# A ring of ten weight slots instead of nine, an expert loop of five instead of three, and two slots loaded between the last dense weights

## The chip, the cores and the metric

The kernel runs on one core of a Trainium2 chip. The metric is the device time of one execution in microseconds (us), the median over runs. One MB here is 10^6 bytes where a rate is meant; a slot of the ring holds 2048 KB, that is 2.097 MB.

## The reference

One decoder layer for 256 tokens of width 1024, all in float32. The part that matters here is the last one, a mixture of experts over 32 experts, and what comes just ahead of it:

```python
h = h + merged @ w_out[l]
h = h + cross_attention(rmsnorm(h, norm_cross_w[l]), rmsnorm(mem, norm_mem_w[l]), w_cq[l], w_ckv[l], w_co[l])
h = h + moe_ffn(rmsnorm(h, norm_ffn_w[l]), ...)      # router: top 4 of 32 experts a token
return rmsnorm(h, final_norm_w)

for e in range(N_EXPERTS):                            # inside moe_ffn
    g, up = jnp.split(t @ w_gu[e] + b_gu[e], 2, axis=-1)          # w_gu[e]: 1024 x 2048
    g = jnp.minimum(g, 7.0); up = jnp.clip(up, -7.0, 7.0)
    y = y + gate[:, e:e+1] * (((up + 1.0) * (g * jax.nn.sigmoid(1.702 * g))) @ w_dn[e] + b_dn[e])   # 1024 x 1024
```

## The kernel before

**Dense part.** The projections are cut into dense tiles of 512 rows x 512 columns of weights (1024 KB), `TD` in all, in the order of `ORDER_OF_TILES`. SyncE (SP) loads tile t into `raw[t % 2]`, once `lo_done` says that the tile before the last has been split. ScalarE makes `w_hi` from it (L1007), VectorE `w_lo` (L1368, which counts `lo_done`), and TensorE uses both (L509, `pe_tiles` counts its tiles). The last four dense tiles are those of `w_co`.

**Router.** After the last dense tile TensorE, VectorE and ScalarE compute the router's scores, the four experts of each token and the place of each token in its expert's list (`pos4`; `gate4` holds the weights by which results are combined). With at most 64 tokens an expert one round of the 32 experts is enough.

**Experts.** An expert has six tiles of weights of 2 MB: four of gate and up (`w_gu`, TensorE L848, 3.5 us each) and two of down (`w_dn`, L858). They are loaded in the order in which they are used into a ring of slots: tile m goes into slot m % `RING`, and `RING` is 9. The order of tiles is gate-up of expert 0 (tiles 0 to 3), gate-up of expert 1 (4 to 7), down of expert 0 (8, 9), gate-up of expert 2, down of expert 1, and so on to tile 191. TensorE counts `moe_tiles` after each tile, and SP's `refill` waits for that count before it loads the next tile into the same slot. The loop (`Fori`) of each engine holds three experts a turn (`UNROLL`), ten turns; two experts stand outside it, so the last tiles and the final norm come after the loop. In a turn the engines also gather an expert's tokens, clamp, activate and transpose (`gg`, `gs`, `uu`, `aa`, `xg`, `xe`, `ae`), and add the result to `h` (`oex`, `back`).

**SP is one queue, in program order.** A wait in it holds everything behind it. Slots 0 and 1 are loaded between dense weights. After all dense weights come, in this order and each behind a wait for the memory that the slot lies in: slots 2, 3, 4, 6, 5, 7, 8, then `fw` (the final norm's weights, 512 KB), then the loop. All of SP's transfers go through one DMA queue.

**Memory.** Slots lie where the dense part's tensors were: at 32, 48, 0, 92 and 64 KB of the arena and in four buffers of dense weights. The 16 KB from 16 KB on hold the loop's small tiles.

Of the kernel before, what the change touches and what calls it, by code (L numbers as in the profile page):

```python
# [7 lines left out]
P = 128  # L8
# [10 lines left out]
D = 1024  # L19
# [21 lines left out]

TK, TN = 4, 512
RAW, HL = 2, 3
RING = 9
UNROLL = 3

# [120 lines left out]
def layer(nc, A, out):  # L169

    ctx = ExitStack()
    with ctx:
# [3 lines left out]
        def place(name, shape, dt=F32, at=None):  # L176
            size = int(np.prod(shape[1:])) * (2 if dt == BF16 else 4)
            where = top[0] if at is None else at
            t = nc.alloc_sbuf_tensor_at(name, shape, dt, offset=where)
            if at is None:  # L180
                top[0] += -(-size // 32) * 32
            return t
# [12 lines left out]
            w_lo.append(weights(f"w_lo{i}", F32R))  # L195
        h = place("h", [P, NT, D])
        ident = place("ident", [P, P])
        upto = place("upto", [P, P])
        before = place("before", [P, P])
        ones = place("ones", [P, P])  # L200
        before_b = place("before_b", [P, P], BF16)
        ones_b = place("ones_b", [P, P], BF16)
        iota = place("iota", [P, 2 * SLOTS])
        pick = place("pick", [P, ROUNDS * NE])
        halves = place("halves", [P, P])
        vecs = place("vecs", [P, NV])
        rows = place("rows", [P, NR])
        stat = place("stat", [P, 64])
        dts = place("dts", [P, NT, SH])
        a_t = place("a_t", [P, NT, SH])  # L210
        acum = place("acum", [P, NT, SH])
        ddt = place("ddt", [P, SH])
        tmp_at = top[0]
        tmp32 = place("tmp32", [P, 6, NT * SH])
        hits = place("hits", [P, NT, TOPK, NE], at=tmp_at)
# [4 lines left out]
        def overlay(start):  # L220

            cursor = [arena + start]

            def put(name, shape, dt=F32):
                t = place(name, shape, dt, at=cursor[0])
                cursor[0] += -(-int(np.prod(shape[1:])) * (2 if dt == BF16 else 4) // 32) * 32
                assert cursor[0] <= nc.sbuf_usable_end, (name, cursor[0])
                return t
            return put, cursor
# [51 lines left out]
        cpt = [put(f"cpt{i}", [P, NT, T]) for i in range(2)]  # L281

        ring_at = [arena + at * KB for at in (32, 48, 0, 92, 64)]
        ring_at += [weights_at[held] for held in ("raw0", "w_hi0", "w_hi1", "w_hi2")]
        assert len(ring_at) == RING
        ring = [place(f"ring{i}", [P, 4 * D], at=at) for i, at in enumerate(ring_at)]
        put, cur = overlay(80 * KB)
        fw = put("fw", [P, D])
        put, cur = overlay(16 * KB)
        xe = put("xe", [P, KD, SLOTS])  # L290
        ae = put("ae", [P, KD, SLOTS])
        gg = put("gg", [P, TN])
        gs = put("gs", [P, TN])
        uu = put("uu", [P, TN])
        aa = put("aa", [P, TN])
        oex = put("oex", [P, TN])
        back = put("back", [P, T])
        gate4 = put("gate4", [P, NT, ROUNDS * NE])
        assert cur[0] <= arena + 32 * KB
        put, cur = overlay(108 * KB)  # L300
        bst = put("bst", [P, 3 * TN])
        put, cur = overlay(122 * KB)
        pos4 = put("pos4", [P, NT, ROUNDS * NE])
        sel = put("sel", [P, NT, SLOTS])
        selg = put("selg", [P, NT, P])
        bsg = put("bsg", [P, P], F32R)
        bsd = put("bsd", [P, P], F32R)
        logit = put("logit", [P, NT, NE])
        mask = put("mask", [P, NT, NE], BF16)
        gate = put("gate", [P, NT, NE])  # L310
        top8 = put("top8", [P, NT, 8])
        idx8 = put("idx8", [P, NT, 8], U32)
        last_pass = put("last_pass", [P, 1], I32)
        put, cur = overlay(116 * KB)
        btab = put("btab", [P, 3 * TN], F32R)
        assert cur[0] <= arena + 122 * KB
        put, cur = overlay(84 * KB)
        u2t = put("u2t", [P, KD, T])
        put, cur = overlay(84 * KB)
        xg = put("xg", [P, TN])  # L320
        put, cur = overlay(28 * KB)
        by_expert = put("by_expert", [P, NT, P])
        put, cur = overlay(108 * KB)
        u2 = put("u2", [P, NT, D])
# [68 lines left out]
        def _(sp):  # L393
# [6 lines left out]
            def load_gu(slot, expert, k):  # L400

                sp.dma_start(ring[slot][:, :], w_gu[expert, k, :, :]).then_inc(S(f"ring{slot}_loaded"), 16)
# [5 lines left out]
            for t, (n, i) in enumerate(ORDER_OF_TILES):  # L408
                kind, _, w, row, col, tiles = BLOCKS[n]
                dst = raw[t % RAW]  # L410
                if t >= RAW:
                    sp.wait_ge(S("lo_done"), t - RAW + 1)
                loaded = S(f"raw{t % RAW}_loaded")
                if kind == "kvdt":
                    r = TK * P * i
                    sp.dma_start(dst[:, :, 0:2 * KVD], w_slice(w, r, C_K, 2 * KVD)).then_inc(loaded, 16)
                    sp.dma_start(dst[:, :, 2 * KVD:2 * KVD + SH], w_slice(w, r, C_DT, SH)).then_inc(loaded, 16)
                else:
                    sp.dma_start(dst[:, :, :], w_slice(w, row + TK * P * i, col)).then_inc(loaded, 16)
                if t == LAST_TILE["o", 1]:  # L420
                    wait_read(sp, "gate", (1, 1))
                    load_gu(0, 0, 0)
                if t == LAST_TILE["cv", 0]:
                    sp.wait_ge(S("merged_hi"), KD // 2)
                    sp.wait_ge(S("mem_hi"), KD // 2)
                    load_gu(1, 0, 1)

            def load_tile(m):

# [6 lines left out]
                    else:  # L436
                        load_dn(m % RING, nth, r - GU_TILES)

            sp.wait_ge(S("pe_tiles"), LAST_TILE["cq", 1] + 1)
            load_tile(2)  # L440
            sp.wait_ge(S("pe_tiles"), LAST_TILE["cv", 1] + 1)
            load_tile(3)
            sp.wait_ge(S("cprobs_made"), CH)
            load_tile(4)
            sp.wait_ge(S("pe_tiles"), TD - 2)
# [4 lines left out]
            load_tile(7)  # L450
            sp.wait_ge(S("pe_tiles"), TD)
            load_tile(8)
            sp.dma_start(fw[:, :], A["final_norm_w"].to_broadcast([P, D])).then_inc(S("fw_loaded"), 16)

            sp.wait_ge(S("rounds_made"), 1)
            end = sp.value_load(last_pass[0:1, 0:1], min_val=PASSES[0], max_val=PASSES[-1])
# [23 lines left out]
            for part in range(2):  # L480
                cols = slice(2 * D * part, 2 * D * part + 2 * D)
                sp.dma_start(ring[j % RING][:, cols], w_dn[experts[1], DN_TILES - 1, :, cols]
                             ).then_inc(S(f"last_half{part}_loaded"), 16)
            for c in range(NT):
                sp.wait_ge(S("out_rows"), c + 1)
                sp.dma_start(out[0, c * P:(c + 1) * P, :], h[:, c, :]).then_inc(S("stored"), 16)
# [5 lines left out]
        def _(pe):  # L492
# [408 lines left out]
            def turn_acts(nth, first=False):  # L901

                pe.wait_ge(S("act_made"), nth)
                if not first:
                    pe.wait_ge(S("ae_made"), nth - 1)
                for j in range(TK):
                    res = tr(bank[3][:, j * P:(j + 1) * P], aa[:, j::TK], ident[:, :])  # L907
                res.then_inc(S("acts_turned"), 1)

            def turn_back(nth, first=False):  # L910
# [88 lines left out]
        def _(act):  # L999
# [298 lines left out]
            def silu_gate(nth):  # L1298

                act.wait_ge(S("gate_clamped"), nth)  # L1300
                A_(gs[:, :], gg[:, :], ACT.Silu, scale=ALPHA).then_inc(S("gate_silu"), 1)  # L1301

            def move_acts(nth):

# [43 lines left out]
            A_(stat[:, 49:50], ident[:, 0:1], ACT.Sqrt)  # L1348
            for c in range(NT):
                act.wait_ge(S("tokens_done"), c + 1)  # L1350
                A_(ring[c][:, 0:D], h[:, c, :], ACT.Square, accum_out=stat[:, 52 + c:53 + c]).then_inc(S("out_ms"), 1)
                act.wait_ge(S("out_var"), c + 1)
                A_(stat[:, 54 + c:55 + c], stat[:, 54 + c:55 + c], ACT.Sqrt).then_inc(S("out_sd"), 1)

# [2 lines left out]
        def _(dve):  # L1357
# [45 lines left out]
            def stage(what, arg):  # L1403
# [228 lines left out]
                elif what == "router":  # L1632
# [4 lines left out]
                    for c in range(NT):  # L1637
                        if c == 1:
# [12 lines left out]
                                     ).then_inc(S("mask_made"), 1)  # L1651
                    V.tensor_scalar(stat[:, 44:46], top8[:, :, 0:1].rearrange("p c o -> p (c o)"), -1.0, None, ALU.mult
                                    ).then_inc(S("top_made"), 1)

                    use.full(5)
                    place_ = bank[5][:, 0:2 * NE].rearrange("p (c e) -> p c e", c=NT)
# [216 lines left out]
            def activate(tiles, nth):  # L1873

                wait_tiles(dve, tiles)
                V.tensor_scalar(gg[:, :], bank[0][:, :], LIMIT, None, ALU.min).then_inc(S("gate_clamped"), 1)  # L1876
                V.tensor_scalar(uu[:, :], bank[1][:, :], LIMIT, -LIMIT, ALU.min, ALU.max).then_inc(S("up_clamped"), 1)
                dve.wait_ge(S("up_clamped"), nth)
                dve.wait_ge(S("gate_silu"), nth)
                V.scalar_tensor_tensor(aa[:, :], uu[:, :], 1.0, gs[:, :], ALU.add, ALU.mult).then_inc(S("act_made"), 1)  # L1880

            def add_tokens(nth, c):

# [65 lines left out]
        def _(pool):  # L1949
# [29 lines left out]
            ch.wait()  # L1979
            ch.done(G.tensor_copy(dist[:, T:T + P], dist[:, P:T]))  # L1980
            for k in range(P // NE):
                ch.done(G.affine_select(out=pick[:, :], in_=pick[:, :], compare_op=ALU.not_equal, fill=1.0,
                                        base=-NE * k, pattern=[[0, ROUNDS], [-1, NE]], channel_multiplier=1))
                ch.wait()
            G.tensor_copy(cur_small[:, :], ident[:, 0:1]).then_inc(S("consts_made"), 1)
# [45 lines left out]
                pool.wait_ge(S("bias_split"), 2 * i + 3)  # L2031
            def pick_bias(to, idx, sem):

                column = idx if isinstance(idx, int) else pool.snap(pool.to_reg(idx), min_val=0, max_val=NE * ROUNDS - 1)
                G.tensor_tensor(to[:, :], halves[:, :], pick[:, bass.ds(column, 1)].to_broadcast([P, P]), ALU.mult  # L2035
                                ).then_inc(S(sem), 1)

# [51 lines left out]
```

## Time and profile before

| | us |
|---|---|
| median of 3 runs (1411.8 to 1412.65) | 1412.23 |
| the profiled execution, its own time | 1411.39 |
| its span, first to last instruction | 1409.0 |
| TensorE busy (share of the span) | 1335.0 (95%) |
| VectorE, ScalarE, GpSimd busy | 536.1, 379.6, 61.8 |
| chain that ended last: TensorE, DMA | 64%, 28% |

A matmul's busy time is modelled from a pipeline, so a busy TensorE is not yet one at its peak; the granted clock was full (mean 0.996) over the span. The DMA row of the page gives the busy share of the 16 DMA engines and what they moved, in 40 slices of 35.2 us.

### The profile page before, as it was taken

Reading aid. Unit: us, or ns where it says so; the run is one execution under the profiler, and the core shown is the slowest. Engines: PE = TensorE matmul, PEld = TensorE weight load, DVE = VectorE, ACT = ScalarE, POOL = GpSimd, SP = SyncE. Lnnn points to the kernel's source line nnn. Section 1 sums busy time; section 2 is a strip of 40 time slices with the busy share of each in tenths; the row PEclk is TensorE's granted clock in tenths of the full one; section 3 lists DMA queues with packets and bytes.
Section 4 is the critical chain, followed back from the end, with each engine's and each line's share of the span. In section 5 each row is a group of like instructions: output and inputs, shape, how many; then the busy total and the mean of one; then the engine's idle time right before and its main releaser. Section 6 shows DMA issues by size and latency. Waiting matters only on the chain.

```text
span 1409.0 us, 18161 instructions
## 1 busy us (share of the span) xinstructions
PE 1335.0 (95%) x7084; PEld 716.5 (51%) x7084; DVE 536.1 (38%) x973; ACT 379.6 (27%) x566; POOL 61.8 (4%) x124
## 2 busy tenths in 40 slices
PE   6999999999998999999999999999999999999996
PEld 6899988778897633333333333333333333333332
DVE  4778879777554412122222212122121221212212
ACT  5676677564454401001001100010000100001001
POOL 2000000001400000000000000000000000000000
PEclk9999999999999999999999999999999999999999
DMA  6543545536754899999999999999999999999995
GB/s 203 185 135 120 186 173 180 210 139 205 277 208 187 344 420 427 428 428 428 428 428 429 427 429 427 429 428 428 428 427 428 427 429 428 428 428 428 428 429 225
DMA packets 66873, 481.55 MB, mean 342 GB/s; under 512 B 5904, under 2 KB 7088, under 8 KB 42000
## 3 DMA queue, kind: packets, MB, share of 16 engines
q1 hardware_dynamic: 64704, 473.74, 82.3%
q0 software_dynamic: 2128, 7.24, 1.5%
q8 instruction: 29, 0.48, 0.1%
q14 instruction: 12, 0.10, 0.0%
HBM read 479.88 MB, written 1.08 MB: 341 GB/s over the span
## 4 chain that ended last, share of the span: by engine, by line
PE 64%; DMA 28%; DVE 4%; ACT 3%; issue 1%; SPq 0%; DVEq 0%; ACTq 0%
DMA ring<-in_w_dn 27%; PE bank L509 22%; PE bank L848 19%; PE bank L858 8%; PE bank L927 3%; PE bank L871 3%; DMA raw<-in_w_in 1%; PE bank L907 1%; PE bank L889 1%; DVE conv L1796 1%; PE bank L880 1%; ACT w_hi L1007 1%; DVE w_lo L1368 1%; PE bank L636 1%; PE bank L689 1%
## 5 line engine op out<-in xcount | busy, mean ns | idle before, releaser
L848 PE MATMUL bank<-ring,xe 128*64 128x512 f32 x2048 | 446.5, 594 | 1.0 <-DVE xe L1894 0.9
L848 PEld LDWEIGHTS bank<-ring,xe 128*64 128x64 f32 x2048 | 144.4, 137 | 298.4 <-issue 282.6
L858 PE MATMUL bank<-ring,ae 128*64 128x512 f32 x1008 | 227.2, 596 | 34.5 <-DMA ring<-in_w_dn 34.5
L1888 DVE TENSOR_TENSOR h<-bank,h 128x512 f32<-128x512 f32 x124 | 79.9, 687 | 260.7 <-PE bank L927 260.7
L1368 DVE TENSOR_TENSOR w_lo<-raw,w_hi 128x2048 fp32r<-128x2048 f32 (+1 forms) x66 | 152.5, 2314 | 54.9 <-ACT w_hi L1007 54.6
L509 PE MATMUL bank<-xta,w_hi 128*128 128x256 f32 x912 | 169.0, 286 | 0.3 <-issue 0.3
L858 PEld LDWEIGHTS bank<-ring,ae 128*64 128x64 f32 x1008 | 72.8, 137 | 186.7 <-issue 146.4
L1876 DVE TENSOR_SCALAR gg<-bank 128x512 f32<-128x512 f32 x32 | 22.1, 692 | 376.6 <-PE bank L848 376.6
L1301 ACT ACTIVATE gs<-gg 128x512 f32<-128x512 f32 x32 | 20.2, 630 | 457.9 <-DVE gg L1876 457.9
L509 PEld LDWEIGHTS bank<-xta,w_hi 128*128 128x128 f32 x912 | 140.8, 189 | 4.6 <-issue 3.4
L1007 ACT ACTIVATE w_hi<-raw 128x2048 fp32r<-128x2048 f32 (+1 forms) x66 | 124.7, 1894 | 58.9 <-DMA raw<-in_w_gate 18.3
L509 PE MATMUL bank<-xta,w_lo 128*128 128x256 f32 x456 | 128.7, 282 | 0.0
L509 PEld LDWEIGHTS bank<-xta,w_lo 128*128 128x128 f32 x456 | 85.6, 188 | 0.0
L1320 ACT ACTIVATE oex<-bank 128x512 f32<-128x512 f32 x32 | 19.1, 597 | 220.5 <-PE bank L858 213.9
L927 PE MATMUL bank<-oex,back 64*128 64x512 f32 x248 | 70.0, 640 | 3.7 <-DVE h L1888 0.7
L871 PE MATMUL bank<-u,sel 128*64 128x512 f32 x256 | 61.9, 604 | 0.1
L509 PE MATMUL bank<-w_hi,xtb 128*128 128x512 f32 x192 | 61.5, 401 | 0.0
L2035 POOL TENSOR_TENSOR bsg<-halves,pick 128x128 fp32r<-128x128 f32 x32 | 12.8, 399 | 930.1 <-PE bank L889 930.1
L1894 DVE TENSOR_TENSOR xe<-bank,vecs 128x512 f32<-128x512 f32 x32 | 22.1, 692 | 70.0 <-PE bank L880 70.0
L509 PE MATMUL bank<-w_hi,xta 128*128 128x512 f32 (+1 forms) x160 | 47.0, 377 | 0.0
L509 PE MATMUL bank<-w_hi,xts 128*128 128x512 f32 x128 | 42.9, 418 | 3.4 <-DVE conv L1796 3.4
L509 PEld LDWEIGHTS bank<-w_hi,xtb 128*128 128x128 f32 x192 | 35.7, 189 | 8.6 <-issue 0.5
(305 smaller groups left out, 1240.7 us busy)
## 6 DMA issues: line engine op xcount, KB each, us to landing
ring<-in_w_gu SPq DMA_DIRECT2D x128, 2048.0 KB, 35.1
ring<-in_w_dn SPq DMA_DIRECT2D x63, 2048.0 KB, 36.6
raw<-in_w_in SPq DMA_DIRECT2D x24, 1024.0 KB, 5.0
raw<-in_w_ssm_o SPq DMA_DIRECT2D x8, 1024.0 KB, 5.0
raw<-in_w_gate SPq DMA_DIRECT2D x8, 1024.0 KB, 5.1
raw<-in_w_ckv SPq DMA_DIRECT2D x8, 1024.0 KB, 5.0
gm<-decay_rows POOLq DMA_DIRECT2D x8, 512.0 KB, 4.4
raw<-in_w_attn_o SPq DMA_DIRECT2D x4, 1024.0 KB, 6.8
```

What stands on the lines that cost most here:

```text
L509: res = mm(outp, a, b, start=first and n == 0 and j == 0, stop=last and n == len(pairs) - 1 and j == 2, skip_group_check=True)
L848: res = mm(bank[b][SLOTS * n:SLOTS * n + SLOTS, :], xe[:, 2 * k + kk, :], w[:, at:at + TN], start=False, stop=k == GU_TILES - 1 and kk == ...
L858: res = mm(bank[2][SLOTS * n:SLOTS * n + SLOTS, :], ae[:, 4 * q + kk, :], ring[m % RING][:, cols], start=False, stop=q == DN_TILES - 1 and ...
L871: res = mm(bank[4][SLOTS * n:SLOTS * n + SLOTS, :], sel[:, c, :], u2[:, c, TN * n:TN * n + TN], start=c == 0, stop=c == 1, skip_group_chec ...
L927: res = mm(bank[6 + n][:, :], back[r, c * P:(c + 1) * P], oex[r, :], start=True, stop=True)
L1007: return A_(hi, src, ACT.Copy)
L1301: A_(gs[:, :], gg[:, :], ACT.Silu, scale=ALPHA).then_inc(S("gate_silu"), 1)
L1320: A_(oex[:, :], bank[2][:, :], ACT.Copy).then_inc(S("oex_made"), 1)
L1368: V.tensor_tensor(w_lo[t % HL][:, :, 0:width], raw[t % RAW][:, :, 0:width], w_hi[t % HL][:, :, 0:width].bitcast(F32), ALU.subtract).then_i ...
L1876: V.tensor_scalar(gg[:, :], bank[0][:, :], LIMIT, None, ALU.min).then_inc(S("gate_clamped"), 1)
L1888: res = V.tensor_tensor(h[:, c, cols], bank[6 + n][:, :], h[:, c, cols], ALU.add)
L1894: V.tensor_tensor(xe[:, :, :].rearrange("p (n j) s -> p j n s", n=2), bank[4][:, :].rearrange("p (j n s) -> p j n s", n=2, s=SLOTS), ffn_s ...
```

## The change

`RING` goes from 9 to 10 and `UNROLL` from 3 to 5, so a turn of the loop has 30 tiles and each slot again meets a fixed place in it; the loop takes six turns instead of ten. The tenth slot lies at 16 KB of the arena. The small tiles that were there move to 80 KB and 122 KB and onto constants and router tensors that are dead by then; two of them disappear, as `Silu` writes over its input `gg` and the product over `uu`. The columns of `pos4`, `gate4` and `pick` grow from 128 to 136, since a turn may name experts past the last; VectorE fills the new ones with two memsets in the router. Slots 2 and 3 are loaded between the last dense weights, tile 9 goes where `fw` was loaded, and `fw` is loaded after the last expert tile, into slot 2.

```diff
-RING = 9
-UNROLL = 3
+RING = 10
+UNROLL = 5
+COLS = 136
...
-        ring_at += [weights_at[held] for held in ("raw0", "w_hi0", "w_hi1", "w_hi2")]
+        ring_at += [weights_at[held] for held in ("raw0", "w_hi0", "w_hi1", "w_hi2")] + [arena + 16 * KB]
...
+        fw = place("fw", [P, D], at=ring_at[2])
         put, cur = overlay(80 * KB)
-        fw = put("fw", [P, D])
-        put, cur = overlay(16 * KB)
         xe = put("xe", [P, KD, SLOTS])
...
                     load_gu(1, 0, 1)
+                if t == TD - 3:
+                    sp.wait_ge(S("pe_tiles"), LAST_TILE["cq", 1] + 1)
+                    load_gu(2, 0, 2)
+                if t == TD - 2:
+                    sp.wait_ge(S("pe_tiles"), LAST_TILE["cv", 1] + 1)
+                    load_gu(3, 0, 3)
...
-            sp.wait_ge(S("pe_tiles"), LAST_TILE["cq", 1] + 1)
-            load_tile(2)
-            sp.wait_ge(S("pe_tiles"), LAST_TILE["cv", 1] + 1)
-            load_tile(3)
             sp.wait_ge(S("cprobs_made"), CH)
             load_tile(4)
...
             load_tile(8)
-            sp.dma_start(fw[:, :], A["final_norm_w"].to_broadcast([P, D])).then_inc(S("fw_loaded"), 16)
+            load_tile(9)
...
+            wait_tiles(sp, end * (UNROLL * TILES) + 3)
+            sp.dma_start(fw[:, :], A["final_norm_w"].to_broadcast([P, D])).then_inc(S("fw_loaded"), 16)
             for c in range(NT):
                 sp.wait_ge(S("out_rows"), c + 1)
...
-                A_(gs[:, :], gg[:, :], ACT.Silu, scale=ALPHA).then_inc(S("gate_silu"), 1)
+                A_(gg[:, :], gg[:, :], ACT.Silu, scale=ALPHA).then_inc(S("gate_silu"), 1)
...
+                    ch.done(V.memset(pos4[:, :, ROUNDS * NE:COLS], MASKED))
+                    ch.done(V.memset(gate4[:, :, ROUNDS * NE:COLS], 0.0))
...
-                V.scalar_tensor_tensor(aa[:, :], uu[:, :], 1.0, gs[:, :], ALU.add, ALU.mult).then_inc(S("act_made"), 1)
+                V.scalar_tensor_tensor(uu[:, :], uu[:, :], 1.0, gg[:, :], ALU.add, ALU.mult).then_inc(S("act_made"), 1)
```

**SP's queue at the end of the dense part, before.** `raw_49` and `raw_50` are the two buffers of dense weights, `ring_121` to `ring_129` are slots 0 to 8.

```order
L419 DMA raw_49<-in_w_co 128x4x512 [waits lo_done]
L419 DMA raw_50<-in_w_co 128x4x512 [waits lo_done]
L419 DMA raw_49<-in_w_co 128x4x512 [waits lo_done]
L419 DMA raw_50<-in_w_co 128x4x512 [waits lo_done]
L402 DMA ring_123<-in_w_gu 128x4096 [waits pe_tiles]
L402 DMA ring_124<-in_w_gu 128x4096 [waits pe_tiles]
L402 DMA ring_125<-in_w_gu 128x4096 [waits cprobs_made]
L402 DMA ring_127<-in_w_gu 128x4096 [waits pe_tiles]
L402 DMA ring_126<-in_w_gu 128x4096 [waits lo_done]
L402 DMA ring_128<-in_w_gu 128x4096 [waits pe_tiles]
L406 DMA ring_129<-in_w_dn 128x4096 [waits pe_tiles]
L453 DMA fw<-in_final_norm_w 128x1024
```

The same place after the change, where `ring_128` to `ring_137` are slots 0 to 9.

```order
L418 DMA raw_49<-in_w_co 128x4x512 [waits lo_done]
L418 DMA raw_50<-in_w_co 128x4x512 [waits lo_done]
L401 DMA ring_130<-in_w_gu 128x4096 [waits pe_tiles]
L418 DMA raw_49<-in_w_co 128x4x512 [waits lo_done]
L401 DMA ring_131<-in_w_gu 128x4096 [waits pe_tiles]
L418 DMA raw_50<-in_w_co 128x4x512 [waits lo_done]
L401 DMA ring_132<-in_w_gu 128x4096 [waits cprobs_made]
L401 DMA ring_134<-in_w_gu 128x4096 [waits pe_tiles]
L401 DMA ring_133<-in_w_gu 128x4096 [waits lo_done]
L401 DMA ring_135<-in_w_gu 128x4096 [waits pe_tiles]
L405 DMA ring_136<-in_w_dn 128x4096 [waits pe_tiles]
L405 DMA ring_137<-in_w_dn 128x4096
```

Slot 2 now stands ahead of the last but one dense load and slot 3 ahead of the last one; a tenth slot takes the place of `fw`.

**VectorE in the router, after.** Before, the same rows stand without the two memsets.

```order
L1655 TENSOR_SCALAR stat<-top_78 128x2
L1657 MEMSET pos_146 128x2x8
L1658 MEMSET gate_70 128x2x8
L1663 SCALAR_TENSOR_TENSOR logit<-bank,mask 128x64 [waits mask_made,bank5_full]
L1665 TENSOR_SCALAR pos_146<-logit 128x2x32 [waits dve_own]
```

The two memsets were added between the row that negates the top scores and the row that waits for the count of tokens in bank 5.

## Rows read from the trace of the kernel before

**Rows 1.** The page: span, and GB/s moved in 40 slices of the span

```profile
span 1409.0 us, 18161 instructions
...
GB/s 203 185 135 120 186 173 180 210 139 205 277 208 187 344 420 427 428 428 428 428 428 429 427 429 427 429 428 428 428 427 428 427 429 428 428 428 428 428 429 225
```

**Rows 2.** Busy time by stage: PE, PEld, DVE, ACT, POOL; clock, DMA share, GB/s

```profile
700.00:1000.00 300.00, 288.10 (x1320) 102.26 (x1316) 62.87 (x123) 28.70 (x51) 7.56 (x20) 1.00 1.01 428
```

**Rows 3.** Waits of PE, 500 to 1400 us: us in total, times, longest

```profile
PE bank L858 <- DMA ring<-in_w_dn: 34.5, 39, 1.2
```

**Rows 4.** Timeline of PE: gate-up matmuls of successive experts, early and late

```profile
561.44 13.95 PE L848 MATMUL bank<-ring,xe 128*64 128x512 f32 x64
...
588.61 13.95 PE L848 MATMUL bank<-ring,xe 128*64 128x512 f32 x64
...
1245.52 13.95 PE L848 MATMUL bank<-ring,xe 128*64 128x512 f32 x64
...
1274.93 13.95 PE L848 MATMUL bank<-ring,xe 128*64 128x512 f32 x64
```

**Rows 5.** The chain that ended last: start, us, what

```profile
1285.63 38.05 DMA ring<-in_w_dn
...
1344.45 37.99 DMA ring<-in_w_dn
...
1382.49 3.65 PE bank L858 x16
...
1399.63 0.11 DVE h L1931
```

**Rows 6.** SP's queue at the end of the dense part: start, us, issues

```profile
425.95 20.09 SPq L419 DMA_DIRECT2D raw<-in_w_co  x3
...
446.46 1.30 SPq L402 DMA_DIRECT2D ring<-in_w_gu  x3
...
464.11 5.95 SPq L402 DMA_DIRECT2D ring<-in_w_gu  x3
...
476.65 0.33 SPq L406 DMA_DIRECT2D ring<-in_w_dn  x1
...
477.02 0.43 SPq L453 DMA_DIRECT2D fw<-in_final_norm_w  x1
...
491.22 0.35 SPq L406 DMA_DIRECT2D ring<-in_w_dn  x1
```

**Rows 7.** KB, us to landing, of the issues at 445.67, 476.65, 477.02, 491.22 us

```profile
raw<-in_w_co SPq DMA_DIRECT2D x1, 1024.0 KB, 5.6
...
ring<-in_w_dn SPq DMA_DIRECT2D x1, 2048.0 KB, 9.8
...
fw<-in_final_norm_w SPq DMA_DIRECT2D x1, 512.0 KB, 10.7
...
ring<-in_w_dn SPq DMA_DIRECT2D x1, 2048.0 KB, 7.8
```

**Rows 8.** DMA's busy tenths, 484 to 496 us, slices of 0.3 us

```profile
DMA  8969479997000000000000000009926399799999
```

**Rows 9.** Timeline of PE, 484 to 548 us: the first expert's gate-up

```profile
487.36 13.95 PE L848 MATMUL bank<-ring,xe 128*64 128x512 f32 x64
```

**Rows 10.** Timeline of ACT, 440 to 462 us, first and last of it

```profile
445.17 1.09 ACT L1279 ACTIVATE cv<-bank 128x512 f32<-128x512 f32 x2 [1.85 <-PE bank L509]
...
459.00 1.91 ACT L1007 ACTIVATE w_hi<-raw 128x2048 fp32r<-128x2048 f32 x1
```

**Rows 11.** Timeline of DVE in the router, and a memset there

```profile
482.24 0.22 DVE L1658 SCALAR_TENSOR_TENSOR logit<-bank,mask 128x64 f32<-128x64 f32 x1 [0.23 <-PE bank L771]
...
484.25 0.06 DVE L1862 MEMSET tmp<- 128x1 f32 x1
```

**Rows 12.** DMA queues: instruction packets of the span; all packets, 700 to 888 us

```profile
q8 instruction: 29, 0.48, 0.1%
...
DMA packets 5523, 80.48 MB, mean 428 GB/s; under 512 B 611, under 2 KB 611, under 8 KB 611
q1 hardware_dynamic: 5523, 80.48, 100.6%
```

More of the change, by code:

```diff
@@ L197, in layer @@
         ident = place("ident", [P, P])
+        upto_at = top[0]
         upto = place("upto", [P, P])
@@ L203, in layer @@
         iota = place("iota", [P, 2 * SLOTS])
-        pick = place("pick", [P, ROUNDS * NE])
+        pick = place("pick", [P, COLS])
         halves = place("halves", [P, P])
@@ L208, in layer @@
         stat = place("stat", [P, 64])
+        gate4 = place("gate4", [P, NT, COLS], at=upto_at)
+        dts_at = top[0]
         dts = place("dts", [P, NT, SH])
@@ L212, in layer @@
         ddt = place("ddt", [P, SH])
+        logit = place("logit", [P, NT, NE], at=dts_at)
+        gate = place("gate", [P, NT, NE], at=dts_at + 256)
+        mask = place("mask", [P, NT, NE], BF16, at=dts_at + 512)
+        top8 = place("top8", [P, NT, 8], at=dts_at + 640)
+        idx8 = place("idx8", [P, NT, 8], U32, at=dts_at + 704)
+        last_pass = place("last_pass", [P, 1], I32, at=dts_at + 768)
         tmp_at = top[0]
@@ L292, in layer @@
         gg = put("gg", [P, TN])
-        gs = put("gs", [P, TN])
         uu = put("uu", [P, TN])
-        aa = put("aa", [P, TN])
         oex = put("oex", [P, TN])
-        back = put("back", [P, T])
-        gate4 = put("gate4", [P, NT, ROUNDS * NE])
-        assert cur[0] <= arena + 32 * KB
+        xg = put("xg", [P, TN])
+        assert cur[0] <= arena + 92 * KB
         put, cur = overlay(108 * KB)
@@ L302, in layer @@
         put, cur = overlay(122 * KB)
-        pos4 = put("pos4", [P, NT, ROUNDS * NE])
+        pos4 = put("pos4", [P, NT, COLS])
         sel = put("sel", [P, NT, SLOTS])
@@ L307, in layer @@
         bsd = put("bsd", [P, P], F32R)
[L308 to L313, printed above, removed]
+        back = put("back", [P, T])
         put, cur = overlay(116 * KB)
@@ L318, in layer @@
         u2t = put("u2t", [P, KD, T])
-        put, cur = overlay(84 * KB)
-        xg = put("xg", [P, TN])
-        put, cur = overlay(28 * KB)
+        put, cur = overlay(82 * KB)
         by_expert = put("by_expert", [P, NT, P])
@@ L906, in turn_acts @@
                 for j in range(TK):
-                    res = tr(bank[3][:, j * P:(j + 1) * P], aa[:, j::TK], ident[:, :])
+                    res = tr(bank[3][:, j * P:(j + 1) * P], uu[:, j::TK], ident[:, :])
                 res.then_inc(S("acts_turned"), 1)
@@ L1350, in _ @@
                 act.wait_ge(S("tokens_done"), c + 1)
-                A_(ring[c][:, 0:D], h[:, c, :], ACT.Square, accum_out=stat[:, 52 + c:53 + c]).then_inc(S("out_ms"), 1)
+                A_(ring[4 + c][:, 0:D], h[:, c, :], ACT.Square, accum_out=stat[:, 52 + c:53 + c]).then_inc(S("out_ms"), 1)
                 act.wait_ge(S("out_var"), c + 1)
@@ L1981, in _ @@
             for k in range(P // NE):
-                ch.done(G.affine_select(out=pick[:, :], in_=pick[:, :], compare_op=ALU.not_equal, fill=1.0,
+                ch.done(G.affine_select(out=pick[:, 0:ROUNDS * NE], in_=pick[:, 0:ROUNDS * NE],
+                                        compare_op=ALU.not_equal, fill=1.0,
                                         base=-NE * k, pattern=[[0, ROUNDS], [-1, NE]], channel_multiplier=1))
@@ L2032, in pick_bias @@
             def pick_bias(to, idx, sem):
-                column = idx if isinstance(idx, int) else pool.snap(pool.to_reg(idx), min_val=0, max_val=NE * ROUNDS - 1)
+                column = idx if isinstance(idx, int) else pool.snap(pool.to_reg(idx), min_val=0, max_val=COLS - 1)
                 G.tensor_tensor(to[:, :], halves[:, :], pick[:, bass.ds(column, 1)].to_broadcast([P, P]), ALU.mult
```

## The prediction

> **What bounds the kernel now.** I read the page's slices first. The DMA engines move 120 to 277 GB/s in the first 13 slices, 344 and 420 in the next two, and then 427 to 429 in every slice but the last [rows 1]. The table by stage says the same of 700 to 1000 us: DMA share 1.01 at 428 GB/s, TensorE 288.10 us busy out of 300 [rows 2]. So from about 500 us on two things are near their limit, and the waits and the timeline say which one leads. TensorE waits only for down weights, 34.5 us in 39 waits [rows 3]. Early in the loop it takes an expert every 588.61 - 561.44 = 27.17 us without such waits; late it takes one every 1274.93 - 1245.52 = 29.41 us [rows 4]. The chain that ended last gives the same period from the DMA's side: two links start at 1285.63 and 1344.45, 58.82 us apart for two experts, that is twelve tiles, or 4.90 us a tile; 2.097 MB in 4.90 us is 428 GB/s [rows 5]. So TensorE alone would need 27.2 us an expert, the weights 29.4, and the wait is what TensorE has gained on them. From issue to landing a load takes 38.0 us [rows 5], 7.8 tiles: the queue always has seven loads behind the current one, so the stream is bound by its rate and not by how soon a slot is free.
>
> The end follows from one landing. The last wait for weights ends at 1382.45 (1344.45 + 37.99); the 26.6 us behind it to 1409.0 are matmuls, the combining and the final norm.
>
> So the question is: how many bytes does the stream have to move from the point where it becomes continuous? For that I read SP's queue and the landings at the end of the dense part [rows 6, 7]. Slots 2, 3 and 4 are issued from 446.46 on, 6, 5 and 7 between 464.11 and 470.06, slot 8 at 476.65, `fw` at 477.02. Slot 8 lands at 476.65 + 9.8 = 486.45, `fw` at 477.02 + 10.7 = 487.7. Now all nine slots are full. The first gate-up begins at 487.36 and takes 13.95 us for four tiles [rows 9], so tile 0 is used up at 490.85, and the first refill (tile 9) is issued at 491.22 and lands 7.8 us later, at 499.0. Between, the DMA engines stand still for seventeen slices of 0.3 us, 5.1 us [rows 8]. From there on the stream never stops.
>
> **The tenth slot: -4.9 us.** In the changed kernel tile 9 takes `fw`'s place in the queue. It needs no wait of its own and lands one tile time behind slot 8, at 486.45 + 4.90 = 491.35. The first refill is tile 10 instead of tile 9. It is still issued at 491.22, since it waits for tile 0 to be used up, and with nothing ahead would land 7.8 us later at 499.0, which asks that the queue be empty by 499.0 - 4.9 = 494.1. It is, by 2.7 us. So at 499.0 tile 10 has landed where before it was tile 9, and every later tile lands one tile time earlier, 4.90 us. The place is the 5.1 us in which the engines stood still. I take 4.90 whole: the work it fills is idle now, and what follows it starts at the same time.
>
> Does TensorE let the end move by as much? The stream's lead makes it wait later and less: 34.5 - 4.9 = 29.6 us of waits should remain, in about 34 waits instead of 39 (an expert has two and loses 2.2 us). As the waits stay above zero, the last landing still sets the end: 1382.45 becomes 1377.55, with the same 26.6 us behind it.
>
> **Slots 2 and 3 earlier: 0.** Slot 2 is issued behind the dense load of 425.95 [rows 6]. Slot 3 waits for the tile that ends at about 445.15 (ScalarE moves its result at 445.17 [rows 10]) and lands at about 445.2 + 7.8 = 453.0. The last dense load follows it in the one queue; it is issued at 445.67 as before, since the split that it waits for ends then, but lands at 453.0 + 2.45 = 455.4 instead of 445.67 + 5.6 = 451.3 [rows 7]. ScalarE starts on it at 459.00 [rows 10], so 3.6 us are left; without that cover the delay would go straight into the router. The slot behind, 4, then lands at 460.3, but slot 6 is issued at 464.11 because its memory is free only then, so the engines stand still for some five us there instead of at 430 to 445, and slots 6, 5, 7, 8 and 9 land one behind the other as above. What is loaded early is given back in that wait. It would be worth something only if the fill reached past 494.1.
>
> **`fw` at the end: 0.** Before, its 0.52 MB (1.2 us) moved inside the pause. Now it is the last load: tile 191 lands two tiles after 1377.55, at 1387.4, `fw` at 1388.6. VectorE waits for it ahead of its last additions, which start at 1399.63 now [rows 5] and at 1394.7 then: 6.1 us of cover.
>
> **Two memsets: 0 to 0.1.** A memset takes 0.06 us, and the row behind them waits 0.23 us for TensorE's count now [rows 11]. If that cover were gone, 0.12 us would delay tile 0's end and the whole stream. I take 0.
>
> **In place and moved small tiles: 0.** `Silu` and the product write over their inputs; no instruction is added, and the next clamp on VectorE comes behind both anyway. TensorE transposes `uu` long before it is written again.
>
> **The longer loop: 0.** Four turns fewer. At the change of turn TensorE shows nothing: 588.61 begins turn two and stands exactly one body behind 561.44 [rows 4]. So there is nothing to save. What a longer body could cost is a rival below.
>
> **Sum.** 1411.39 (the profiled execution) - 4.90 = 1406.5. The median of the runs is 0.84 above that execution, so I forecast 1412.23 - 4.9 = **1407.3 us**, 0.35% faster.
>
> **Rivals.**
> *Part of the tile (0.06).* If the fill ran later than 494.1, each us of it would be lost. For it: the slot 9 load is the fifth in a row behind the wait of 464.11. Against: that row of loads exists today but for its last, and its landing is measured. If the early slots disturbed the order by up to 4 us, 1.3 would be lost: about 1408.6; up to 1410.
>
> *More than one tile (0.04).* If early slots were bytes saved as well, the stream would be two or three tiles ahead: 1402 or 1397. Against: the stream restarts when tile 0 is used up, whatever lies ready.
>
> *No change (0.05).* The stream's rate is worth as much as the slot. It moves 183 tiles after the pause in some 896 us; a rate lower by 0.55% eats 4.9 us, 1412.2. Slots move to other addresses. Against: nine slots at quite different addresses give 427 to 429 in every slice [rows 1].
>
> *Slower: the loop's code is fetched anew at each turn (0.05).* The mechanism: TensorE's body grows from three experts to five, and if it no longer stays where the code is held, each jump back waits for a fetch. The trace now: 29 instruction packets in the whole span, and from 700 to 888 us, longer than two turns of three experts, all 5523 packets are the weights' [rows 12]; the body of three stays. A body of five is not in the trace. Bounds of a fetch: nothing, or a load with an empty queue, 7.8 us, of which 4.9 are bytes, so 2.9 to 7.8. Six turns have five jumps back: 14.5 to 39 us of TensorE. The 29.6 us of waits that remain absorb that first. So with 2.9 nothing is seen, and with 7.8 the end is 39 - 29.6 = 9.4 us later against 4.9 gained, 4.5 us slower: 1416.7. It decides from 34.5 / 5 = 6.9 us a jump. It would need both the miss and nearly the upper bound, hence the small chance.
>
> The Trainium skill (Runtime: NRT & Kernel Launch, Instruction fetch mechanics) has such a rule: a taken jump whose target is outside the two pages held forces a fetch before execution goes on. The same section gives TensorE 128 KiB and other engines 32 KiB, and by that size the larger body stays, so the rule leaves the sum at -4.9. For the body of three the trace agrees with that size: no packet but the weights' shows over two turns.
>
> **How the numbers follow.** The forecast's own case has 0.80, with a range of its own of 1406.3 to 1408.5 (the runs of before spread over 0.85 us, and 0.1% of rate is 0.9 us). Leaving 0.2 out, the range takes in most of the partial case: 1406.1 to 1409.9. About 0.2%, 2.8 us, is what a measurement of this kernel can tell from no change, so below 1409.4 counts as faster: 0.80 + 0.04 + half of 0.06 = 0.87; same 0.03 + 0.05 = 0.08; slower 0.05.
>
> **What would show it.** Right: no pause, or one under 3 us, between 487 and 493 us in the DMA row; the first refill still issued at 491.2; PE's waits for down weights near 29.6 us; the last wait ending near 1377.6; issue to landing near 43 us (38.0 + 4.9); GB/s unchanged at 428. Wrong: ScalarE waiting for the last dense load after 459.0 and the first gate-up later than 487.4; instruction packets between 700 and 1300 us and gaps on PE at every fifth expert; a rate under 426; a wait of VectorE for `fw` near the end.

## The result and the profile after

The change makes the kernel faster by 14.1 us: the median goes from 1412.01 us (four runs, 1410.12 to 1412.65) to 1397.89 us (1397.23 to 1398.78); ratio 0.9901, 95% interval 0.9889 to 0.9912. I had forecast 1407.3, in a range of 1406.1 to 1409.9. The profiled execution took 1397.88 us with a span of 1396.0.

The page after: the span, and GB/s in 40 slices (of 34.9 us) of the span [rows 1].

```profile
span 1396.0 us, 18059 instructions
...
GB/s 194 183 149 122 180 183 165 228 124 218 285 211 223 349 397 430 431 429 430 432 431 433 430 431 431 430 433 431 432 431 430 432 430 433 430 432 430 431 431 243
```

The first thing to see is a number that I had said would not move: where the slices read 427 to 429, they now read 429 to 433. The table by stage, the same stretch as [rows 2], says it too, and TensorE, which waits less, is busier in it (294.77 us of 300 against 288.10).

```profile
700.00:1000.00 300.00, 294.77 (x1359) 105.70 (x1355) 64.83 (x126) 30.48 (x54) 8.31 (x22) 1.00 1.01 431
```

The chain that ended last, after (start, us, what), as [rows 5]:

```profile
1153.14 41.01 DMA ring<-in_w_dn
...
1211.45 41.05 DMA ring<-in_w_dn
...
1269.83 41.12 DMA ring<-in_w_dn
...
1328.26 41.24 DMA ring<-in_w_dn
...
1369.55 3.65 PE bank L861 x16
...
1386.68 0.11 DVE h L1936
```

Two experts take (1328.26 - 1153.14) / 3 = 58.37 us, 4.864 us a tile. Before it was 58.80 (between links at 1168.06 and 1344.45, three apart), 4.900 a tile. The last wait ends at 1369.50 instead of 1382.45, and the tail behind it is 26.5 us, as it was.

SP's queue after, at places of [rows 6] (start, us, issues), and then the KB and us to landing of two of them, the last dense load of 444.14 and the first refill of 489.55:

```profile
443.60 0.34 SPq L401 DMA_DIRECT2D ring<-in_w_gu  x1
444.14 0.37 SPq L418 DMA_DIRECT2D raw<-in_w_co  x1
...
474.99 0.80 SPq L405 DMA_DIRECT2D ring<-in_w_dn  x2
489.55 10.62 SPq L401 DMA_DIRECT2D ring<-in_w_gu  x4
```

```profile
raw<-in_w_co SPq DMA_DIRECT2D x1, 1024.0 KB, 9.9
...
ring<-in_w_gu SPq DMA_DIRECT2D x1, 2048.0 KB, 7.7
```

DMA's busy tenths after, 484 to 496 us, slices of 0.3 us, beside [rows 8]:

```profile
DMA  9999899889989992120006999139899998989898
```

The pause of 5.1 us has shrunk to three empty slices with three nearly empty ones ahead of them, 1.8 us: the tenth slot's load stands in place of `fw` and fills most of it, as forecast. The first refill, now tile 10, is issued at 489.55, where tile 9's was at 491.22.

So the 12.95 us by which the last wait ends earlier (1382.45 to 1369.50) split into three terms: one tile more at the restart, 4.9; 180 tiles (10 to 189) at 4.864 instead of 4.900, 6.5; and a restart 1.67 us earlier. The sum is 13.1. I had only the first.

### The profile page after: what moved, and what is told of

The parts are those of the page before. It is cut to its first block, busy times and chain, and to the rows that moved or that the text cites. A ratio compares the mean times of both kernels' runs of the same rounds, so it can differ in the third digit from the quotient of the medians.

```text
span 1396.0 us, 18059 instructions
## 1 busy us (share of the span) xinstructions
PE 1329.3 (95%) x7084; PEld 713.4 (51%) x7084; DVE 537.5 (39%) x975; ACT 379.3 (27%) x566; POOL 62.7 (4%) x124
## 4 chain that ended last, share of the span: by engine, by line
PE 64%; DMA 27%; DVE 5%; ACT 3%; issue 1%; SPq 0%; DVEq 0%; ACTq 0%
DMA ring<-in_w_dn 23%; PE bank L851 20%; PE bank L512 18%; PE bank L861 10%; PE bank L930 4%; PE bank L874 3%; DVE w_lo L1371 2%; PE bank L910 1%; ACT w_hi L1010 1%; PE bank L892 1%; DMA raw<-in_w_in 1%; DVE conv L1801 1%; DMA raw<-in_w_gate 1%; PE bank L883 1%; DMA raw<-in_w_ckv 1%
## 5 line engine op out<-in xcount | busy, mean ns | idle before, releaser
L861 PE MATMUL bank<-ring,ae 128*64 128x512 f32 x1008 | 226.1, 595 | 24.7 <-DMA ring<-in_w_dn 24.7
L1304 ACT ACTIVATE gg<-gg 128x512 f32<-128x512 f32 x32 | 20.2, 630 | 457.9 <-DVE gg L1881 457.9
```

Of the source, the lines that this page charges most:

```text
L861: res = mm(bank[2][SLOTS * n:SLOTS * n + SLOTS, :], ae[:, 4 * q + kk, :], ring[m % RING][:, cols], start=False, stop=q == DN_TILES - 1 and ...
L1304: A_(gg[:, :], gg[:, :], ACT.Silu, scale=ALPHA).then_inc(S("gate_silu"), 1)
```

## The experiments

**Which 32 bytes.** In the code `pick` grew from 128 to 136 columns, 32 bytes a partition, and everything placed behind it moved by 32 bytes. By the code's allocation, with the first free byte at 16512, the arena began at byte 99296 of a partition and now begins at 99328. 99296 is 224 above a multiple of 256; 99328 is 388 x 256. The slots in the dense buffers start 128 above a multiple of 256 in both kernels. (The first free byte stands in no profile; the differences between the runs below follow from the code alone.) So the address was a suspect, beside the ring's depth and the loop. The first two runs move the arena and nothing else, in each kernel:

```diff
+        top[0] += 32
         arena = top[0]
```

> The kernel before with 32 bytes of padding ahead of the arena and nothing else: five of its nine slots, and all of the dense part's tensors, now start at a multiple of 64 bytes as they do after the change (before: 32 bytes past one). Address theory: the period of two experts falls from 58.82 to about 58.4 us and the rate rises from 428 to 431 GB/s, worth some 6 us over the loop, and the dense part ends 1 to 2.6 us earlier as it did after the change; the time falls by 7 to 9 us to about 1404. Depth theory (ten loads in flight instead of nine raise the rate) and loop theory (the longer loop body or the moved small tiles do): no change, 1412. Both sides agree that the pause before the first refill stays at about five us.

> The changed kernel with 32 bytes of padding ahead of the arena, so six of its ten slots and the dense tensors start 32 bytes past a multiple of 64 again. Address theory: it loses 7 to 9 us and keeps only the tenth slot's 4.9 us, about 1406 to 1407, rate 428 GB/s. Depth theory or loop theory: no change, 1398, rate 431.

Measured (each ratio is to the kernel before, run beside it): the kernel before with 32 bytes of padding 1403.3 us (ratio to before 0.9944, interval 0.9927 to 0.9960), the changed kernel with the same padding 1403.96 (0.9945, 0.9929 to 0.9962). The chain's links, the padded kernel of before first, then the padded changed one:

```profile
1161.42 37.63 DMA ring<-in_w_dn
...
1336.52 37.62 DMA ring<-in_w_dn
```

```profile
1156.94 41.49 DMA ring<-in_w_dn
...
1333.33 41.68 DMA ring<-in_w_dn
```

Three pairs of experts lie between the two rows of each: 58.37 us a pair with nine slots and three experts a turn, 58.80 with ten slots and five. The rate goes with the padding and with nothing else of the change. The second run also gives the tenth slot alone, at before's rate: its last wait ends at 1375.01 against 1382.44, 7.43 us earlier, of which 2.55 are its first refill at 488.67 instead of 491.22. The other 4.88 are one tile. The two kernels also differ in the longer loop, the moved small tiles and the early slots; none of these shows in the rate, and the early slots come next.

**Early slots.** Slots 2 and 3 go back behind the dense weights, the rest is the changed kernel:

```diff
-                if t == TD - 3:
-                    sp.wait_ge(S("pe_tiles"), LAST_TILE["cq", 1] + 1)
-                    load_gu(2, 0, 2)
-                if t == TD - 2:
-                    sp.wait_ge(S("pe_tiles"), LAST_TILE["cv", 1] + 1)
-                    load_gu(3, 0, 3)
...
+            sp.wait_ge(S("pe_tiles"), LAST_TILE["cq", 1] + 1)
+            load_tile(2)
+            sp.wait_ge(S("pe_tiles"), LAST_TILE["cv", 1] + 1)
+            load_tile(3)
             sp.wait_ge(S("cprobs_made"), CH)
```

> The changed kernel with slots 2 and 3 loaded after all dense weights, in the order of before. My prediction said that loading them early is worth nothing: within 1 us of the changed kernel, 1398. A rival (early bytes are bytes saved): 5 to 10 us slower, 1403 to 1408.

Measured 1397.39 us (ratio 0.9902, interval 0.9885 to 0.9918), 58.4 us a pair: the early slots are worth nothing that these runs can tell (some 2 us), and the rival that forecast 1403 to 1408 is out.

**Which addresses.** Next, odd multiples of 32 bytes everywhere (base by 32, arena by 32 more); then only in one group of tiles each:

> The kernel before with all of its memory shifted by 32 bytes and the arena by 32 more, so that the four slots in the dense buffers start 32 bytes past a multiple of 64 too: nine of nine instead of five. Address theory with an equal price for each such tile (6.3 us for 102 of 183 tiles): another 5 us in the loop, about 1417, period of two experts about 59.1 us, and a dense part that is slower by some us as well, since its weights move too. Depth or loop theory: 1412.

> The changed kernel with the buffers of dense weights, h and the constants shifted by 32 bytes and the arena by 64: four of ten slots (those in the dense buffers) start 32 bytes past a multiple of 64, the arena's six slots and all small tiles do not. If any odd slot slows the stream, the rate is 428 GB/s (period of two experts 58.8 us) and the time about 1404; by an equal price a slot it is about 429.8 GB/s and 1401. If only something in the arena matters: 431 GB/s, 58.4 us and 1398.

> The changed kernel with all six slots in the arena moved up by 32 bytes and every other tile at a multiple of 64. To make room slots 0, 1, 2 and 3 are loaded after the dense weights, so the time is some us longer for that alone and the reading is the rate. Theory of the slots' address: 428 GB/s, period 58.8 us. Theory of the small tiles (TensorE, VectorE and ScalarE reading tiles that start at an odd 32 bytes take more of the memory's time from the DMA writes): 431 GB/s, 58.4 us.

> The changed kernel with xe, ae, gg, uu, oex and xg moved by 32 bytes and everything else at a multiple of 64. Theory of the small tiles: 428 GB/s, period 58.8 us, about 1404. Theory of the slots: 431 GB/s, 58.4 us, 1398.

> The changed kernel with u2, btab, pos4, sel, selg, bsg, bsd and back moved by 32 bytes and everything else at a multiple of 64. These are read by TensorE in each expert too (u2 in the gathering, btab for the bias). Theory of the small tiles: part or all of the fall from 431 to 428 GB/s, up to 1404. Theory of the slots: 431 GB/s and 1398.

The edits move start addresses by 32 to 128 bytes, as in `e6_arena_slots_odd`; there, to make room, slots 0 to 3 are also loaded late, so its time is longer for that reason too and only its pace is read:

```diff
-        ring_at = [arena + at * KB for at in (32, 48, 0, 92, 64)]
+        ring_at = [arena + at * KB + (96 if at == 92 else 32) for at in (32, 48, 0, 92, 64)]
```

| run | slots at a multiple of 256 bytes | us a tile | median us |
|---|---|---|---|
| before | 0 of 9 | 4.900 | 1412.01 |
| e4_before_all_odd | 0 of 9 | 4.899 | 1410.23 |
| e5_dense_slots_odd | 0 of 10 | 4.895 | 1403.13 |
| e6_arena_slots_odd | 0 of 10 | 4.898 | 1410.39 |
| e7_work_tiles_odd | 5 of 10 | 4.869 | 1398.91 |
| e8_table_tiles_odd | 6 of 10 | 4.864 | 1398.69 |

(Us a tile: the distance of two links of the chain, three pairs of experts apart, over 36. The kernel before ran at 1410.91 us beside `e4_before_all_odd` and at 1411.54 beside the other four.) The small tiles are out: with them odd the stream keeps its pace or nearly (4.864 and 4.869). The slots decide. But my equal price for each odd slot fell in `e4_before_all_odd`, where all nine are odd instead of five and nothing is lost; and `e5_dense_slots_odd` had lost all though its arena stood at a multiple of 64. What these runs share with before is that no slot starts at a multiple of 256 bytes. In `e7_work_tiles_odd` the fourth slot had moved by 64, hence five.

**256 bytes, depth, and chance.** The new theory was tried with all slots at multiples of 256 in both kernels, with a second profile of before, and with the depth alone:

```diff
-        top = [-(-nc.sbuf_base // 32) * 32]
+        top = [-(-nc.sbuf_base // 32) * 32 + 128]
...
+        top[0] += 128
         arena = top[0]
```

> The changed kernel with the memory shifted by 128 bytes and the arena by 256, so that all ten slots start at a multiple of 256 bytes. New theory: a load into a slot that starts at a multiple of 256 bytes takes 4.84 us of the stream, any other 4.90; after the change six of ten do (the arena's), before none does, and in the runs with odd slots none did. Then the four others gain 0.055 us a tile too, 0.4 x 182 x 0.055 = 4 us: about 1394, rate 433 GB/s, period of two experts 58.1 us. Rival (only odd multiples of 32 bytes cost, at once for the whole stream): 431 GB/s, 58.4 us and 1398.

> The kernel before with all nine slots at a multiple of 256 bytes (memory shifted by 128, the arena by 288). Theory of 256 bytes: 183 x 0.06 = 11 us faster than before, about 1400, period 58.1 us; 3 to 4 us faster than the same kernel with the arena alone moved. Rival: as that kernel, 1403 to 1404 and 58.4 us.

> The kernel before, unchanged, for a second profile. The first gate-up began at 487.36 us in the first profile of before and at 483.7 to 486.8 in the kernels run since, aligned or not. If that is chance, it begins anywhere in 483 to 488 here; if the changed layout made the dense part faster, again near 487.4. The period of two experts stays at 58.8 us in any case.

```diff
-                wait_tiles(sp, u * (UNROLL * TILES) + (j + 1))
+                wait_tiles(sp, u * (UNROLL * TILES) + (j + 2))
```

> The changed kernel in which each refill waits for one tile more than its slot needs, so that at most nine of the ten slots are loaded or loading; slots and addresses are those of the changed kernel. If the number of loads in flight has no part in the rate, the rate stays 431 GB/s (58.4 us) and only the stream's start moves: tile 10 is issued when tile 1 is used up, 3.5 us later, so about 1401.4. If depth gave the rate: 428 GB/s, 58.8 us, 1407 or more.

The depth is out: with nine in flight a tile takes 4.864 us (links at 1161.21 and 1336.30). The time is 1402.41, 4.5 us more than the changed kernel, where I expected 3.5. The last wait ends 4.40 us later; 3.24 of that is the first refill (492.79 instead of 489.55). Tile 13 is issued at 509.08 instead of 499.83, and the engines nearly stop a second time at about 510 us, which can hold the rest. The unchanged kernel of before, profiled again, took 1409.98 us with 58.79 us a pair. All slots right (for the kernel before the second line adds 160) gave 4.862 and 4.863 us a tile, 1398.38 and 1401.12 us. (The second is 2.2 us below the 1403.3 of the padded kernel at the same pace; its first refill is 0.8 us earlier, and the rest is not explained.) That refuted the second half of my theory: a fixed gain for each slot would have given 1394. The stream has a floor. The links of the changed kernel with all ten slots right:

```profile
1152.70 41.03 DMA ring<-in_w_dn
...
1327.74 41.03 DMA ring<-in_w_dn
```

**The dose, and writes or reads.** None, two and four of ten, by moving the arena by 128 bytes, slots 2 and 9 back by 128, or all memory by 128; then half of TensorE's reads left out, so that the layer's result lacks half of the products:

```diff
-                for kk in range(2):
+                for kk in (1,):
                     for b in range(2):
...
-                for kk in range(4):
+                for kk in (1, 3):
```

> The changed kernel with the arena 128 bytes further: all ten slots start at an odd multiple of 128 bytes. If only multiples of 256 bytes count: 4.90 us a tile, period of two experts 58.8 us, about 1404. If 64 or 128 bytes are enough: 4.862 us, 58.35 us, 1398.

> As the run before, but slots 2 and 9 stand 128 bytes lower, at a multiple of 256: two of ten. If the loss is in proportion down to a floor (0.062 us for each slot off a multiple of 256, never below 4.862): 4.887 us a tile, period 58.6 us. If a single such slot sets the whole stream right: 4.862, 58.35. If half are needed: 4.90, 58.8.

> The changed kernel with all memory 128 bytes further: the four slots in the dense buffers start at a multiple of 256 bytes, the arena's six do not. Proportion down to a floor: 4.874 us a tile, period 58.5 us. One slot is enough: 58.35. Half are needed: 58.8.

> The kernel before without the first half of every gate-up tile's matmuls and without every other step of the down tiles, so TensorE reads half of each slot (the layer's result leaves that half of the products out); loads and addresses are those of before. If the stream is held back by its own writes: 4.899 us a tile as before, with TensorE waiting much more. If TensorE's reads of the slots take time from the writes: less than 4.899, towards 4.862 or below.

> The changed kernel with all ten slots at a multiple of 256 bytes and half of TensorE's reads left out as in the run before (the layer's result leaves that half of the products out). It asks what holds the stream at 4.862 us a tile once all slots are right: if TensorE's reads do, it falls below 4.862; if another limit of the transfers does, 4.862 stays.

The chains with none, two and four slots right, each with five pairs of experts between its two rows:

```profile
1041.18 41.42 DMA ring<-in_w_dn
...
1334.83 41.41 DMA ring<-in_w_dn
```

```profile
1039.88 41.24 DMA ring<-in_w_dn
...
1332.80 41.23 DMA ring<-in_w_dn
```

```profile
1038.15 41.16 DMA ring<-in_w_dn
...
1330.52 41.15 DMA ring<-in_w_dn
```

Their times, from one run each, are 1404.78, 1402.52 and 1400.16 us. The links give 58.73, 58.58 and 58.47 us a pair, or 4.894, 4.882 and 4.873 us a tile; with five, six and ten slots right it was 4.869, 4.864 and 4.862. One tenth of the slots is worth 0.005 to 0.006 us a tile on average, so some 0.053 for the tile itself, until 4.862 is nearly reached at about six; more gives nothing that counts.

The landings show the same load by load. Take the distance of each load's landing from the one before, averaged by slot over tiles 40 to 187. With two slots right these two take 4.838 us and the other eight 4.893; with four right, 4.840 and 4.894; in the changed kernel, 4.845 and 4.894; in the padded kernel of before, 4.841 and 4.893. With all ten right every slot stands at 4.856 to 4.868. So a right slot saves 0.05 us on its own load, and a second limit, an average of 4.862 over the stream, takes over when most are right; single loads among slower ones go below it.

128 bytes are not enough: with none right every slot starts at an odd multiple of 128, and with all ten right every slot lies 128 bytes further. Nor are 512 needed: the arena's slots start at a multiple of 512 in the changed kernel and 256 past one in the kernel with all ten right, and the stream is as fast.

With half of the reads, at before's addresses, TensorE waits for every load. The links are then nine tiles apart:

```profile
1073.90 41.91 DMA ring<-in_w_dn
...
1338.44 41.89 DMA ring<-in_w_dn
```

(1338.44 - 1073.90) / 54 = 4.899 us a tile: unchanged, though a loss that came from TensorE's reading should have shrunk with it. The last run, with all slots right, has 58.35 us between links at 1260.62 and 1318.97, 4.862 a tile: halving the reads doesn't move the floor either. (Their times, 1406.84 and 1390.3 us, are lower than those of the kernels that they come from also because slots are used up sooner and the end has fewer matmuls; they are not compared here.)

## Why the prediction was wrong

**The forecast failed in the term for moved memory, which I put at 0.** "In place and moved small tiles: 0" counted instructions and waits, not addresses, and the widening of `pick` that moved the slots was in my text only as two memsets. Moved memory put six of the ten slots at a multiple of 256 bytes, where before none of nine stood, and that measured 6.5 us (180 tiles at 4.864 instead of 4.900). The same error stands in the rival *no change*: I had written that a rate changed by 0.55% is worth the whole slot, and dismissed it because nine slots "at quite different addresses" gave one rate. They were different in kilobytes and alike in what counts, since none was at a multiple of 256; a constant that all samples share can't be seen by comparing them. I also let the rate vary to one side only.

**The stream's start, taken as fixed at 491.22, moved by 1.67 us.** The first gate-up began at 487.36 and after at 485.70. This part stays open. The same kernel can repeat well (before: 487.36 and 486.92), but the kernel with late slots, at the changed kernel's addresses, issued the dense load of 425.95 at 422.57 and the changed one at 424.47, before the code of the two differs. Over all runs the first gate-up begins anywhere from 483.7 to 487.4. Addresses may have a part in this too: in the six profiles whose arena starts 128 or 224 bytes past a multiple of 256 (the kernel before in its two profiles and with half of the reads, and the runs with none, two and four slots right) it begins at 486.5 to 487.4, in the thirteen others at 483.7 to 486.8. No run was made to test that, and kernels with the same addresses still differ by 2 us.

**The tenth slot, 4.90: right.** 4.88 measured at before's rate. The margin was smaller than the 2.7 us of the forecast, though: slot 8 lands at 484.89 and tile 9 at 490.69, 5.80 us behind it and not 4.90, and tile 10 lands at 497.25, so 1.7 us were left.

**Slots 2 and 3, 0: right**, by the working given. The last dense load now lands at 444.14 + 9.9 = 454.0, and ScalarE starts on it at 457.40, 3.4 us later (forecast 3.6).

```profile
457.40 1.90 ACT L1010 ACTIVATE w_hi<-raw 128x2048 fp32r<-128x2048 f32 x1
```

**`fw`, 0: right.** It is issued at 1339.0 and lands 41.4 us later, at 1380.4, ahead of the additions at 1386.68; no wait for it shows. **Memsets, 0: right.** They take 0.07 us each and the row behind them still waits for TensorE:

```profile
480.31 0.07 DVE L1658 MEMSET gate<- 128x16 f32 x1
480.58 0.23 DVE L1663 SCALAR_TENSOR_TENSOR logit<-bank,mask 128x64 f32<-128x64 f32 x1 [0.20 <-PE bank L774]
```

**The longer loop, 0: right, and its rival out.** From 700 to 888 us all packets are the weights' again, and so they are in the whole stretch from 700 to 1300 us, some four turns of five experts (17773 packets). From the second expert on, until the waits for weights begin, every expert starts 27.17 to 27.18 us behind the one before, with no gap at any fifth one. So with a body of five experts no jump back shows a fetch.

```profile
DMA packets 5571, 81.05 MB, mean 431 GB/s; under 512 B 624, under 2 KB 624, under 8 KB 624
...
q1 hardware_dynamic: 5571, 81.05, 100.7%
```

**TensorE's waits.** I expected 29.6 us in about 34; there are 24.7 in 31, since the faster stream takes from them too.

```profile
PE bank L861 <- DMA ring<-in_w_dn: 24.7, 31, 1.2
```

**Issue to landing**, expected at 43 us, is 41.1. Depth adds 3.4 us to it and not 4.9 (37.6 with nine in flight, 41.0 to 41.1 with ten at the same rate), about the 3.5 us that TensorE needs for a tile; the better rate takes off some 0.4 (41.5 with ten at before's rate). It bears on nothing here, since the queue is never empty.

The rival *more than one tile* had the right time, but its mechanism, early slots as saved bytes, is refuted.

## What to carry to other kernels

In a kernel bound by a stream of loads, look at the start address of every load's destination in bytes, not only at its size: here 32 bytes of shift, from a table made 8 columns wider, was worth more than the tenth slot. When a change moves memory, work out the addresses modulo 256 on both sides before calling the move free, and let the stream's rate vary in both directions: 0.1% of it is 0.9 us. And price an extra buffer by the pause that it fills, once; a queue that is always full gained no pace from depth here.

## What the runs showed of the hardware

A load of 2 MB into 128 rows of 16 KB, in a queue that is never empty, takes 4.894 us if every destination starts at an odd multiple of 128 bytes, 4.895 to 4.900 in the other layouts without a multiple of 256, and some 0.053 less for each one that starts at a multiple of 256, with a floor of 4.862 (431 GB/s) for the whole stream. The Trainium skill (DMA: Bandwidth & Descriptors, How a descriptor splits into AXI transactions) has the rule for the first half: a transaction starts at a multiple of 256 bytes, so a descriptor that doesn't start there costs one more; by that, an estimate for rows of 16 KB is 65 transactions for 64, 1.6%. The runs agree in the threshold and give 0.053 / 4.894 = 1.1%. That the transaction more is what costs the time is not shown: no run counts transactions. What the floor is stays open; with all slots right nine of them give 4.863 and ten 4.862, and leaving out half of TensorE's reads doesn't move it.

None of the kernels that compute the whole layer is clearly faster than the changed one: late slots gave 1397.39 us, all slots at 256 bytes 1398.38, both within the changed kernel's own spread (1397.23 to 1398.78).
